# Head-major staging layout in DRAM: fewer loads of queries and keys, other stores

## The chip, the cores and the metric

The kernel runs on one core of a Trainium2 chip. The metric is the device time in microseconds of one execution of the whole program. The core has a TensorE (PE) for matmuls and transposes, a VectorE (DVE), a ScalarE (ACT) and a GpSimd (POOL). SyncE (SP) runs no arithmetic here: it waits on semaphores and issues nearly every DMA. The transfers themselves are done by 16 DMA engines, which all queues share.

## The reference

One decoder layer on 1024 tokens of width 1024, all in float32. Cut to what matters:

```python
h = x @ w_in + b_in                       # -> qa, ka, va, qb, kb, vb, qc, z
oa = banded_causal_attention(rope(qa), rope(ka), va, 127, sinks)   # 8 query heads, 2 key heads
ob = dilated_attention(rope(qb), rope(kb), vb)                     # 4 heads, 3 dilations merged
mk, mv = split(mem @ w_mem)                                        # 256 memory tokens
oc = memory_attention(qc, mk, mv)                                  # 4 heads
y = concat([rms(oa), rms(ob), rms(oc)]) * g_branch * silu(z)
x = layer_norm(2 ** 0.25 * x + y @ w_out)
```

Every head has 64 dimensions. Scores are taken from a query split into a high and a low float32r part, against keys whose high and low parts lie in the upper and lower 64 partitions.

## The kernel before, in words

**Projection stage.** The columns of the input projection are cut into nine chunks of 256. Chunk 0 (the values of branch B) is done first, and then 31 jobs follow, one PSUM bank (`wide`, three of them in turn) each: eight of keys and values of branch A, one of memory keys (`mk`), two of memory values, four of branch C's queries (`qc`), four of branch B's keys (`kb`) and twelve of queries (`q`). A matmul of a float32 pair is done as three float32r products (L700 to L702). PE may start job n when DVE has read the bank of job n - 3 (`h_read`, L687).

**Turned jobs.** The jobs `mk`, `qc`, `kb` and `q` (21 in all) come out transposed, with 128 rows of channels and 256 tokens. For `kb` and `q` the weight columns are reordered on the host (`halves_first`), so that the first 128 rows are the first 32 dimensions of all four heads and the next 128 rows are the last 32 dimensions. DVE adds the bias and rotates (`finish_turned`), ACT rounds the high part into `spill[m % 2]` (`turned_hi`, L949), DVE subtracts for the low part (`turned_lo`, L1174 and L1177). `m` counts turned jobs, so there are two spill buffers, and ACT waits in L938 until the stores of turned job m - 2 have landed before it overwrites their buffer.

**Through DRAM.** Rows of four heads have to become per-head tiles of 64 rows, twice over (a copy for the high and one for the low half of the partitions). That is done by a trip through DRAM: SP stores the spill buffer into `mk_spill`, `kb_spill` or `q_spill` (`store_turned`, L553), and loads it back as `k_c`, `k_b` (`load_turned_keys`, L569) or, for each unit of attention, as `q_pair` (`load_queries`, L582 for branch C and L588 for A and B). In DRAM the layout before is half by row by token, as the spill buffer has it.

**Order on SP.** In `block.sync` one loop runs over the jobs: weight chunks first, then the store of this job, the load of the keys of job n - 2, and from job 28 on the load of the queries of unit n - 28. Then come the last queries of the first four units, `mask_b` (L607), and a loop over iterations v: the queries of unit v + 3, gate weights, output weights (`load_wo`, L614), residuals and stores. SP works strictly in this order, so a wait holds up all behind it.

**Attention stage.** 80 units, ten for each block of 128 tokens: four of branch A (two heads each), four of B (one head each), two of C (two heads each). In iteration v PE transposes the probabilities of unit v - 2, takes the scores of unit v - 1 (L805, L806), multiplies gate or output weights as filler (L752 to L754, L777 to L779, L868), and multiplies unit v - 3 with the values (L835). DVE and ACT wait before this stage until the stores of the last two turned jobs have landed (L1309 and L1035), as `prob` lies where `spill` was. Query tiles are in a ring of four (`q_pair`), and a load for unit u waits for the scores of unit u - 4.

Of the kernel before, what the change touches and what calls it, by code (L numbers as in the profile page):

```python
# [33 lines left out]
F32 = mybir.dt.float32  # L34
# [5 lines left out]
P = 128  # L40
SEQ = 1024
DM = 1024
MEM = 256
NB = SEQ // P
NBM = MEM // P
KT = DM // P
HD = 64
HA, GA = 8, 2
HB = 4
HC = 4  # L50
# [8 lines left out]
C = 256  # L59
# [13 lines left out]
GROUP = 4  # L73
# [10 lines left out]
def units():  # L84

    out = []
    for i in range(NB):
        window = min(i + 1, 2)
        a = [("a", i, 2 * j, 2, window) for j in range(HA // 2)]
        b = [("b", i, j, 1, i + 1) for j in range(HB)]  # L90
        c = [("c", i, 2 * j, 2, NBM) for j in range(HC // 2)]
        if i < NB - 1:
            out += [c[0], b[0], a[3], b[1], a[2], b[3], a[1], b[2], a[0], c[1]]
        else:
            out += [a[0], b[0], a[1], b[2], a[2], b[3], a[3], b[1], c[0], c[1]]
    return out


UNITS = units()
# [8 lines left out]
QS = 4  # L108
QUERIES_AT = 28
# [79 lines left out]
def query_heads(u):  # L189

    kind, i, h0, heads, _ = UNITS[u]
    g, h = {"a": divmod(h0, GROUP), "b": (2, h0), "c": (3, h0)}[kind]
    return i, g, slice(h, h + heads)


def key_chunks(u):

    kind, _, _, heads, nk = UNITS[u]
    if kind != "b":
        return [(0, C * (heads - 1) + nk * P)]  # L200
    return [(c, min(c + HALF, nk * P)) for c in range(0, nk * P, HALF)]
# [65 lines left out]
def layer(nc, x, x_t, mem_t, w_qkv, w_gate, w_mem, b_in, sinks, g_branch, w_out, ln_gain, ln_bias,  # L267
          b_turned, ident_d, rope_d, cos_d, sin_d, mask_a_d, mask_b_d, q_spill, kb_spill, mk_spill, out):
    plan = Plan()
    jobs, kinds = plan.jobs, plan.chunks  # L270
    n_jobs, n_units = len(jobs), len(UNITS)

    with ExitStack() as ctx:
        def sem(name):
            return ctx.enter_context(nc.semaphore(name))
# [5 lines left out]
        spilled = [sem(f"spilled{s}") for s in range(2)]  # L281
        turned_keys_in, q_in = sem("turned_keys_in"), [sem(f"q_in{s}") for s in range(QS)]
# [41 lines left out]
        def at(name, shape, dt, offset):  # L324
            return nc.alloc_sbuf_tensor_at(name, shape, dt, offset=offset)
# [7 lines left out]
        def nbytes(*shape):  # L333
            return 4 * int(np.prod(shape))
# [20 lines left out]
        k_b = at("k_b", [P, HB, SEQ], F32R, Region(nbytes(HB, SEQ)).base)  # L355
        k_c = at("k_c", [P, HC, MEM], F32R, Region(nbytes(HC, MEM)).base)
# [23 lines left out]
        spill = [at(f"spill{s}", [P, 2, 2, C], F32R, r_t.base + s * nbytes(SEQ)) for s in range(2)]  # L380
        q_at = r_t.base + nbytes(2 * SEQ)
        q_pair = [at(f"q_pair{s}", [P, 2, 2 * P], F32R, q_at + s * nbytes(2, 2, P)) for s in range(QS)]
# [49 lines left out]
        def f32(ap):  # L432
            return ap.bitcast(F32)
# [27 lines left out]

        rotated = [n for n in plan.turned if kinds[jobs[n][0]][0] in ("kb", "q")]

        def spills(n):

            m = plan.turned.index(n)
            return spilled[m % 2], 32 * (m // 2 + 1)

        def queries(u):

            return q_in[u % QS], sum(32 if UNITS[w][0] == "c" else 64 for w in range(u % QS, u + 1, QS))

        def query_job(u):

            i, g, _ = query_heads(u)
            c = next(c for c, k in enumerate(kinds) if k[3] == g)
            return jobs.index((c, i * P // C))
# [9 lines left out]
        def scores_turn(u):  # L487

            return plan.wide["scores", u, len(key_chunks(u)) - 1]
# [9 lines left out]
        def _(sp):  # L499
# [20 lines left out]
            for k in range(KT):  # L520
                for h in range(2):
                    cols = slice(h * HALF, (h + 1) * HALF)
# [20 lines left out]
            def store_turned(n):  # L543

                c, i = jobs[n]
                kind, m = kinds[c][0], plan.turned.index(n)
                sp.wait_ge(turn_split, m + 1)
                for half in range(2):
                    if kind in ("mk", "kb"):
                        dst = (mk_spill if kind == "mk" else kb_spill[i])[half].rearrange("r (c t) -> r c t", c=2)  # L550
                    else:
                        dst = q_spill[2 * i:2 * i + 2, kinds[c][3], half].rearrange("b r t -> r b t")
                    sp.dma_start(dst, f32(spill[m % 2][:, half, :, :])).then_inc(spilled[m % 2], 16)  # L553

            def load_turned_keys(n):

                c, i = jobs[n]
                sp.wait_ge(*spills(n))
                for half in range(2):
                    for piece in range(2):  # L560
                        cols = slice(piece * C, (piece + 1) * C)
                        if kinds[c][0] == "mk":
                            dst = k_c[piece * HD:(piece + 1) * HD, 2 * half:2 * half + 2, :]
                            src = mk_spill[half, :, cols].rearrange("(h d) t -> d h t", d=HD)
                        else:
                            row = piece * HD + half * HD // 2
                            dst = k_b[row:row + HD // 2, :, i * C:(i + 1) * C]
                            src = kb_spill[i, half, :, cols].rearrange("(h d) t -> d h t", d=HD // 2)
                        sp.dma_start(f32(dst), src).then_inc(turned_keys_in, 16)  # L569

            def load_queries(u):

                i, g, heads = query_heads(u)
                n = heads.stop - heads.start
                if u >= QS:
                    sp.wait_ge(wide_full, scores_turn(u - QS) + 1)
                sp.wait_ge(*spills(query_job(u)))
                for twin in range(2):
                    if UNITS[u][0] == "c":
                        dst = q_pair[u % QS][twin * HD:(twin + 1) * HD, :, :]  # L580
                        src = q_spill[i, g, heads.start // 2].rearrange("(h d) t -> d h t", d=HD)
                        sp.dma_start(f32(dst), src).then_inc(q_in[u % QS], 16)  # L582
                        continue
                    for half in range(2):
                        row = twin * HD + half * HD // 2
                        dst = q_pair[u % QS][row:row + HD // 2, 0:n, :]
                        src = q_spill[i, g, half].rearrange("(h d) t -> d h t", d=HD // 2)[:, heads, :]
                        sp.dma_start(f32(dst), src).then_inc(q_in[u % QS], 16)  # L588

            for n in range(n_jobs):  # L590
                for c in range(4, len(kinds)):
                    if plan.last_job[c - 3] == n:
                        load_chunk(c)
                if plan.last_job[6] == n:
                    for f in range(2):
                        load_gate(f)
                if n in plan.turned:
                    store_turned(n)
                before = n - 2
                if before in plan.turned and kinds[jobs[before][0]][0] in ("mk", "kb"):  # L600
                    load_turned_keys(before)
                if n >= QUERIES_AT:
                    load_queries(n - QUERIES_AT)
            for u in range(n_jobs - QUERIES_AT, QS):
                load_queries(u)
# [51 lines left out]
        def _(pe):  # L657
# [125 lines left out]
            def score(u):  # L783
                kind, i, h0, heads, nk = UNITS[u]
                q = q_pair[u % QS]
                pe.wait_ge(*queries(u))
                if u == 0:
                    pe.wait_ge(h_read, n_jobs)
                    pe.wait_ge(turned_keys_in, 64 * (MEM // C + SEQ // C))
                    last = plan.narrow["keys", len(plan.key_jobs) - 1]  # L790
                    pe.wait_ge(narrow_read[last % 2], last // 2 + 1)
                if u >= 2:
                    pe.wait_ge(probs_ready, u - 1)
                for c, (lo, hi) in enumerate(key_chunks(u)):
                    _, bank = bank_of(wide, plan.wide, ("scores", u, c))
                    for hh in range(heads):
                        h = h0 + hh
                        if kind == "a":
                            dst = bank[:, hh * C:hh * C + nk * P]
                            keys = k_a[:, h // (HA // GA), (i + 1 - nk) * P:(i + 1) * P]  # L800
                        elif kind == "b":
                            dst, keys = bank[:, 0:hi - lo], k_b[:, h, lo:hi]
                        else:
                            dst, keys = bank[:, hh * C:(hh + 1) * C], k_c[:, h, :]
                        pe.matmul(dst, q[:, hh, 0:P], keys, start=True, stop=False)  # L805
                        mm = pe.matmul(dst, q[:, hh, P:2 * P], keys, start=False, stop=True)  # L806
                    mm.then_inc(wide_full, 1)
# [651 lines left out]
```

## Time and profile before

| | |
|---|---|
| median of three runs | 535.26 us (534.63 to 535.97) |
| the profiled execution | 535.26 us |
| its span, first to last instruction | 533.3 us |
| PE busy | 509.3 us, 95% |
| DVE, ACT, POOL busy | 296.1, 250.0, 72.7 us |
| mean granted clock of PE | 0.991 of full |
| DMA packets, data | 49743, 66.14 MB |

The span is the core's part of the execution; 1.96 us lie around it. The busy share of an engine is a mean over stages. What a stage is worth is read from who waits for whom in it. "SPq" in a row is the issuing of a DMA by SP, with the time that SP took over it; "to landing" is the time from an issue until its semaphore has all 16 increments. "DMA share" is the busy share of the 16 DMA engines together.

### The profile page before, as it was taken

The numbers are of one execution on the slowest core, as the hardware profiler recorded it, in microseconds if no ns is written. First come the engines' busy times: TensorE is split into PE (matmuls) and PEld (weight loads), VectorE is DVE, ScalarE is ACT, GpSimd is POOL, SyncE is SP. The second block draws the span as 40 slices with busy tenths as digits, with TensorE's granted clock in tenths as the row PEclk, the third lists the DMA queues.
The fourth block names the chain that finished last, engine by engine and source line by source line (L and its number), as shares of the span: only waits on it lengthen the run. The fifth ranks groups of instructions, "written<-read, shape, count | busy, mean of one in ns | idle before, by whom it ended". The sixth has DMA issues, their size and how long they took to land.

```text
span 533.3 us, 9893 instructions
## 1 busy us (share of the span) xinstructions
PE 509.3 (95%) x3560; PEld 469.0 (88%) x3560; DVE 296.1 (56%) x900; ACT 250.0 (47%) x532; POOL 72.7 (14%) x53
## 2 busy tenths in 40 slices
PE   4999999999999979999999989999999999999993
PEld 4999999999999968888888878998889989889982
DVE  4686545466666424434434476665757565565534
ACT  5622212021202045665565588574657465565530
POOL 0000000000000001101111000241414140311415
PEclk9999999999999989999999999999999999999998
DMA  8960553467432443323212576233233324141021
GB/s 291 375 188 13 188 161 111 145 210 216 168 110 80 139 128 110 89 89 101 79 53 91 163 241 214 62 100 97 92 94 91 97 57 139 54 127 41 1 80 79
DMA packets 49743, 66.14 MB, mean 124 GB/s; under 512 B 9248, under 2 KB 39328, under 8 KB 49696
## 3 DMA queue, kind: packets, MB, share of 16 engines
q1 hardware_dynamic: 49120, 64.47, 38.0%
q10 hardware_dynamic: 576, 1.05, 0.6%
q8 instruction: 29, 0.48, 0.4%
q14 instruction: 18, 0.15, 0.1%
HBM read 50.28 MB, written 15.20 MB: 123 GB/s over the span
## 4 chain that ended last, share of the span: by engine, by line
PE 83%; DVE 5%; SPq 4%; DMA 3%; ACT 3%; issue 1%; POOLq 0%; POOL 0%; DVEq 0%; ACTq 0%
PE long_ps L868 15%; PE o_ps L835 11%; PE wide L702 8%; PE wide L700 7%; PE wide L701 7%; PE narrow L817 7%; PE long_ps L777 5%; PE long_ps L778 5%; PE long_ps L779 5%; PE wide L806 4%; PE wide L805 3%; DMA mem_raw<-in_mem_t 2%; ACT prob L1004 1%; SPq L523 1%; PE wide L711 1%; PE wide L713 1%
## 5 line engine op out<-in xcount | busy, mean ns | idle before, releaser
L702 PE MATMUL wide<-x_hi,w_lo 128*128 128x256 f32 x320 | 89.6, 280 | 0.0
L700 PE MATMUL wide<-x_hi,w_hi 128*128 128x256 f32 x320 | 89.4, 279 | 0.2
L701 PE MATMUL wide<-x_lo,w_hi 128*128 128x256 f32 x320 | 89.3, 279 | 0.0
L1004 ACT ACTIVATE prob<-prob,nb 128x256 f32<-128x256 f32 (+7 forms) x96 | 53.0, 583 | 55.7 <-DVE nb L1282 33.3
L1017 ACT ACTIVATE prob_t<-narrow 128x512 f32<-128x512 f32 (+3 forms) x96 | 49.1, 529 | 37.6 <-PE narrow L817 37.2
L949 ACT ACTIVATE spill<-turn 128x512 fp32r<-128x512 f32 x21 | 13.3, 632 | 103.0 <-DVE turn L1162 76.1
L700 PEld LDWEIGHTS wide<-x_hi,w_hi 128*128 128x128 f32 x320 | 59.8, 187 | 0.5 <-issue 0.5
L701 PEld LDWEIGHTS wide<-x_lo,w_hi 128*128 128x128 f32 x320 | 60.2, 188 | 0.0
L702 PEld LDWEIGHTS wide<-x_hi,w_lo 128*128 128x128 f32 x320 | 60.1, 188 | 0.0
L817 PE MATMUL narrow<-ident,prob 128*128 128x128 f32 x328 | 50.7, 279 | 6.9 <-ACT prob L1004 6.5
L1364 POOL TENSOR_TENSOR g_lo<-g_raw,g_hi 128x1024 fp32r<-128x1024 f32 x6 | 14.3, 2387 | 277.1 <-ACT g_hi L954 277.1
L868 PE MATMUL long_ps<-wo_lo,y_hi 128*128 128x512 f32 x128 | 51.7, 404 | 0.0
L868 PE MATMUL long_ps<-wo_hi,y_hi 128*128 128x512 f32 x128 | 51.7, 404 | 0.0
L868 PE MATMUL long_ps<-wo_hi,y_lo 128*128 128x512 f32 x128 | 51.1, 400 | 0.0
L817 PEld LDWEIGHTS narrow<-ident,prob 128*128 128x128 f32 x328 | 38.7, 153 | 9.0 <-ACT prob L1004 8.8
L777 PE MATMUL long_ps<-x_hi,g_hi 128*128 128x512 f32 x112 | 44.8, 400 | 0.0
L778 PE MATMUL long_ps<-x_lo,g_hi 128*128 128x512 f32 x112 | 44.2, 394 | 0.0
L779 PE MATMUL long_ps<-x_hi,g_lo 128*128 128x512 f32 x112 | 44.1, 394 | 0.0
L1373 POOL TENSOR_TENSOR y_lo<-zt,y_hi 128x256 fp32r<-128x256 f32 (+1 forms) x24 | 22.1, 920 | 154.7 <-ACT y_hi L1062 154.7
L835 PEld LDWEIGHTS o_ps<-v_b,prob_t 128*128 128x128 f32 x288 | 37.1, 191 | 2.7
L1299 DVE RECIPROCAL rden<-o_ps 128x1 f32<-128x1 f32 (+1 forms) x48 | 8.0, 168 | 55.4 <-PE o_ps L835 55.4
L1272 DVE CUSTOM_DVE_ANT_0 prob<-wide,mask_a 128x256 f32<-128x256 f32 (+1 forms) x64 | 23.6, 406 | 22.2 <-PE wide L806 22.2
(148 smaller groups left out, 1177.4 us busy)
## 6 DMA issues: line engine op xcount, KB each, us to landing
q_spill<-spill SPq DMA_DIRECT2D x32, 256.0 KB, 2.5
q_pair<-q_spill SPq DMA_DIRECT2D x128, 64.0 KB, 1.9
w_raw<-in_w_qkv SPq DMA_DIRECT2D x12, 512.0 KB, 5.2
x_raw<-in_x_t SPq DMA_DIRECT2D x16, 256.0 KB, 7.9
g_raw<-in_w_gate SPq DMA_DIRECT2D x8, 512.0 KB, 3.5
q_pair<-q_spill SPq DMA_DIRECT2D x32, 128.0 KB, 2.8
q_pair<-q_spill SPq DMA_DIRECT2D x128, 32.0 KB, 1.8
wo_raw<-in_w_out SPq DMA_DIRECT2D x8, 512.0 KB, 4.2
```

What stands on the lines that cost most here:

```text
L700: pe.matmul(dst, w_hi[s][:, k, f], t_hi[:, k, cols], start=(k == 0), stop=False)
L701: pe.matmul(dst, w_hi[s][:, k, f], t_lo[:, k, cols], start=False, stop=False)
L702: mm = pe.matmul(dst, w_lo[s][:, k, f], t_hi[:, k, cols], start=False, stop=(k == KT - 1))
L777: pe.matmul(dst, g_hi[f % 2][:, k, :], x_hi[:, k, cols], start=(k == 0), stop=False)
L778: pe.matmul(dst, g_hi[f % 2][:, k, :], x_lo[:, k, cols], start=False, stop=False)
L779: mm = pe.matmul(dst, g_lo[f % 2][:, k, :], x_hi[:, k, cols], start=False, stop=(k == KT - 1))
L817: t = pe.transpose(bank[:, j * P:(j + 1) * P], prob[u % 2][:, col:col + P], ident[:, :])
L835: mm = pe.matmul(o_ps[:, at_col:at_col + VW], prob_t[w][:, (n % 4) * P:(n % 4 + 1) * P], v_tile(u, t, hh), start=(n == mine[0][0]), stop=( ...
L868: mm = pe.matmul(long_ps[half][:, :], y, w[:, k, half * HALF:(half + 1) * HALF], start=(k == 0 and p == 0), stop=(n == half_done[half]))
L1004: e = act.activation(prob[s][:, cols], src, ACT.Exp, bias=nb[:, r, hh:hh + 1])
L1017: act.activation(prob_t[w % 4][:, 0:size], bank[:, 0:size], ACT.Copy).then_inc(narrow_read[n % 2], 1)
L1272: ttr = dve.tensor_tensor_reduce(prob[s][:, cols], bank[:, cols], mask_a[:, (2 - nk) * P:2 * P], 1.0, -3e38, ALU.add, ALU.max, mx[:, s, hh ...
```

## The change

The three DRAM tensors become head-major: head, dimension, token. A store now scatters rows to their heads, so that a load is one strided block of 64 rows for each half of the partitions.

- Stores. For `mk` and `kb` two DMAs a job as before, for `mk` into two whole heads each, for `kb` into 32 rows of each of the four heads. For `qc` and `q` four DMAs a job instead of two: one for each half and block of 128 tokens.
- Loads of keys: two DMAs a job instead of four.
- Loads of queries: two DMAs a unit instead of four for branches A and B, two as before for C.
- The waits follow the counts: `spill_parts` says how many DMAs a store has; `q_in` counts 32 a unit; `turned_keys_in` 32 a job.
- The added condition `n - QUERIES_AT < n_jobs - QUERIES_AT` always holds, and the two empty lists are not used.

```diff
+        def spill_parts(n):
+            return 2 if kinds[jobs[n][0]][0] in ("mk", "kb") else 4
+
         def spills(n):
             m = plan.turned.index(n)
-            return spilled[m % 2], 32 * (m // 2 + 1)
+            return spilled[m % 2], sum(16 * spill_parts(before) for before in plan.turned[m % 2:m + 1:2])
...
                 sp.wait_ge(turn_split, m + 1)
+                rows = HD if kind in ("mk", "qc") else HD // 2
                 for half in range(2):
+                    if rows == HD:
+                        where = slice(2 * half, 2 * half + 2), slice(0, HD)
+                    else:
+                        where = slice(0, GROUP), slice(half * rows, (half + 1) * rows)
                     if kind in ("mk", "kb"):
-                        dst = (mk_spill if kind == "mk" else kb_spill[i])[half].rearrange("r (c t) -> r c t", c=2)
-                    else:
-                        dst = q_spill[2 * i:2 * i + 2, kinds[c][3], half].rearrange("b r t -> r b t")
-                    sp.dma_start(dst, f32(spill[m % 2][:, half, :, :])).then_inc(spilled[m % 2], 16)
+                        dst = (mk_spill if kind == "mk" else kb_spill[i])[where]
+                        sp.dma_start(dst, f32(spill[m % 2][:, half, :, :])).then_inc(spilled[m % 2], 16)
+                        continue
+                    for b in range(2):
+                        dst = q_spill[2 * i + b, kinds[c][3]][where]
+                        sp.dma_start(dst, f32(spill[m % 2][:, half, b, :])).then_inc(spilled[m % 2], 16)
...
+                for piece in range(2):
+                    sp.dma_start(f32(dst[piece * HD:(piece + 1) * HD]),
+                                 src[:, :, piece * C:(piece + 1) * C].rearrange("h d t -> d h t"))\
+                      .then_inc(turned_keys_in, 16)
...
+                for half in range(2):
+                    sp.dma_start(f32(q_pair[u % QS][half * HD:(half + 1) * HD, 0:n, :]),
+                                 q_spill[i, g, heads].rearrange("h d t -> d h t"))\
+                      .then_inc(q_in[u % QS], 16)
...
-    q_spill = nc.dram_tensor("q_spill", (NB, 4, 2, P, 2 * P), F32, kind="Internal").ap()
-    kb_spill = nc.dram_tensor("kb_spill", (SEQ // C, 2, P, 2 * C), F32, kind="Internal").ap()
-    mk_spill = nc.dram_tensor("mk_spill", (2, P, 2 * MEM), F32, kind="Internal").ap()
+    q_spill = nc.dram_tensor("q_spill", (NB, 4, GROUP, HD, 2 * P), F32, kind="Internal").ap()
+    kb_spill = nc.dram_tensor("kb_spill", (SEQ // C, HB, HD, 2 * C), F32, kind="Internal").ap()
+    mk_spill = nc.dram_tensor("mk_spill", (HC, HD, 2 * MEM), F32, kind="Internal").ap()
```

## Rows read from the trace of the kernel before

**Rows 1.** The page: busy time, share of the span, instructions.

```profile
PE 509.3 (95%) x3560; PEld 469.0 (88%) x3560; DVE 296.1 (56%) x900; ACT 250.0 (47%) x532; POOL 72.7 (14%) x53
```

**Rows 2.** Waits of PE: us in total, times, longest.

```profile
PE long_ps L672 <- ACT x_hi L919: 6.8, 1, 6.8
PE narrow L817 <- ACT prob L1004: 6.5, 7, 2.8
```

**Rows 3.** Waits of SP's queue, same columns.

```profile
SPq L588 <- PE wide L806: 107.3, 57, 3.1
SPq L553 <- DVE spill L1177: 60.2, 16, 7.2
```

**Rows 4.** The chain that ended last, at the handover: start us, us, what.

```profile
184.60 0.38 SPq L553
...
185.03 2.65 DMA q_spill<-spill
...
187.89 0.70 DVE nb L1254
...
189.59 1.11 PE narrow L817 x4
```

**Rows 5.** Timeline at the handover: start us, us, engine, line, operation [idle before].

```profile
184.60 0.89 SPq L553 DMA_DIRECT2D q_spill<-spill  x2
185.54 3.83 SPq L588 DMA_DIRECT2D q_pair<-q_spill  x8
189.41 0.42 SPq L607 DMA_DIRECT2D mask_b<-in_mask_b  x1
...
193.44 0.29 DVE L1266 CUSTOM_DVE_ANT_0 prob<-wide,mask_b 128x128 f32<-128x128 f32 x1 [4.86 <-DMA mask_b<-in_mask_b]
```

**Rows 6.** Tile q_spill: issue duration ns min/median/max.

```profile
L588 SPq DMA_DIRECT2D q_pair<-q_spill x256: 309/423/1615, 181.5 to 477.8; - x128
L553 SPq DMA_DIRECT2D q_spill<-spill x32: 359/430/2061, 77.8 to 185.0; - x32
L582 SPq DMA_DIRECT2D q_pair<-q_spill x32: 573/598/666, 174.6 to 485.8; - x32
```

**Rows 7.** Stretches: bounds, length, busy time of each engine, PEclk, DMA share, GB/s.

```profile
99.80:122.70 22.90, 22.90 (x197) 22.90 (x196) 13.74 (x31) 4.43 (x6) 0.00 (x0) 1.00 0.55 179
122.70:185.00 62.30, 62.30 (x515) 61.59 (x515) 38.55 (x89) 10.76 (x15) 0.00 (x0) 1.00 0.41 136
162.00:168.00 6.00, 6.00 (x54) 6.00 (x52) 4.13 (x9) 1.77 (x3) 0.00 (x0) 1.00 0.27 90
100.00:106.00 6.00, 6.00 (x53) 6.00 (x52) 3.02 (x7) 0.63 (x1) 0.00 (x0) 1.00 0.23 87
156.40:162.00 5.60, 5.60 (x50) 5.60 (x50) 3.02 (x7) 1.39 (x2) 0.00 (x0) 1.00 0.27 94
137.50:138.50 1.00, 1.00 (x11) 1.00 (x10) 0.40 (x2) 0.51 (x1) 0.00 (x0) 1.00 1.04 414
135.00:135.50 0.50, 0.50 (x7) 0.50 (x6) 0.00 (x0) 0.00 (x0) 0.00 (x0) 1.00 0.97 332
```

**Rows 8.** Timeline, first query jobs: ACT's rounding (two of sixteen), a store, a later rounding.

```profile
121.03 0.63 ACT L949 ACTIVATE spill<-turn 128x512 fp32r<-128x512 f32 x1 [3.12 <-DVE turn L1162]
126.69 0.63 ACT L949 ACTIVATE spill<-turn 128x512 fp32r<-128x512 f32 x1 [5.02 <-DVE turn L1162]
...
122.77 0.90 SPq L553 DMA_DIRECT2D q_spill<-spill  x2
...
132.34 0.63 ACT L949 ACTIVATE spill<-turn 128x512 fp32r<-128x512 f32 x1 [5.02 <-DVE turn L1162]
```

**Rows 9.** The chain and ACT's timeline at the first output weights.

```profile
306.40 0.34 SPq L588
...
308.17 3.93 DMA wo_raw<-in_w_out
...
312.13 1.15 ACT L1039 ACTIVATE wo_hi<-wo_raw,g_col 128x1024 fp32r<-128x1024 f32 x1 [0.43 <-DMA wo_raw<-in_w_out]
```

More of the change, by code:

```diff
@@ L462, in layer @@
         rotated = [n for n in plan.turned if kinds[jobs[n][0]][0] in ("kb", "q")]
+        def spill_parts(n):
+            return 2 if kinds[jobs[n][0]][0] in ("mk", "kb") else 4
         def spills(n):
             m = plan.turned.index(n)
-            return spilled[m % 2], 32 * (m // 2 + 1)
-        def queries(u):
-            return q_in[u % QS], sum(32 if UNITS[w][0] == "c" else 64 for w in range(u % QS, u + 1, QS))
+            return spilled[m % 2], sum(16 * spill_parts(before) for before in plan.turned[m % 2:m + 1:2])
         def query_job(u):
@@ L558, in load_turned_keys @@
                 sp.wait_ge(*spills(n))
[L559 to L569, printed above, removed]
+                if kinds[c][0] == "mk":
+                    src, dst = mk_spill, k_c[:, :, :]
+                else:
+                    src, dst = kb_spill[i], k_b[:, :, i * C:(i + 1) * C]
+                for piece in range(2):
+                    sp.dma_start(f32(dst[piece * HD:(piece + 1) * HD]),
+                                 src[:, :, piece * C:(piece + 1) * C].rearrange("h d t -> d h t"))\
+                      .then_inc(turned_keys_in, 16)
             def load_queries(u):
@@ L577, in load_queries @@
                 sp.wait_ge(*spills(query_job(u)))
[L578 to L588, printed above, removed]
+                for half in range(2):
+                    sp.dma_start(f32(q_pair[u % QS][half * HD:(half + 1) * HD, 0:n, :]),
+                                 q_spill[i, g, heads].rearrange("h d t -> d h t"))\
+                      .then_inc(q_in[u % QS], 16)
+            stored_turns, loaded_keys = [], []
             for n in range(n_jobs):
@@ L601, in _ @@
                     load_turned_keys(before)
-                if n >= QUERIES_AT:
+                if n >= QUERIES_AT and n - QUERIES_AT < n_jobs - QUERIES_AT:
                     load_queries(n - QUERIES_AT)
@@ L785, in score @@
                 q = q_pair[u % QS]
-                pe.wait_ge(*queries(u))
+                pe.wait_ge(q_in[u % QS], 32 * (u // QS + 1))
                 if u == 0:
                     pe.wait_ge(h_read, n_jobs)
-                    pe.wait_ge(turned_keys_in, 64 * (MEM // C + SEQ // C))
+                    pe.wait_ge(turned_keys_in, 32 * (MEM // C + SEQ // C))
                     last = plan.narrow["keys", len(plan.key_jobs) - 1]
```

## The prediction

> **What bounds the kernel now.** I read the page's busy shares first, then PE's waits, the chain of waits, SP's waits, and last the stretches of the projection stage with their DMA share. PE is busy in 95% of the span [rows 1]. Its own waits sum to little, and none names a query or key load: the two largest are 6.8 us at the start and 6.5 us in seven waits for probabilities [rows 2]. So through the projection stage PE sets the pace, one turned job in 126.69 - 121.03 = 5.66 us [rows 8]. SP is far from busy: it spends 107.3 us waiting for scores before query loads, and 60.2 us waiting for DVE before stores [rows 3]. A shorter issue mostly lengthens these waits. There are two places where a DMA of this change's kind is on the chain. One is the handover from projection to attention: the last store is issued at 184.60, its second DMA lands 2.65 us after 185.03, and only then DVE takes the first maximum at 187.89 and PE goes on at 189.59 [rows 4], after its longest wait inside the kernel, 2.8 us [rows 2]. The other is at the first output weights, where query loads stand ahead of `wo_raw` on SP, and ACT waits 0.43 us for it [rows 9].
>
> **The change part by part.**
>
> **Issues.** Stores go from 2 x 21 = 42 DMAs to 5 x 2 + 16 x 4 = 74. Key loads go from 20 to 10, query loads from 64 x 4 + 16 x 2 = 288 to 160. An issue takes 309 ns at the least for 32 rows of 1 KB (a B load), 423 as the median of A's and B's loads together (A's have 64 rows), 598 ns for 128 rows (a C load), 430 for a store [rows 6]. An A unit therefore goes from 4 x 0.43 = 1.7 us of SP to 2 x 0.60 = 1.2, a B unit from 4 x 0.33 = 1.3 to 2 x 0.43 = 0.86, a query store from 0.9 to some 1.7. The query loads' saving lies under the 107.3 us that SP waits anyway [rows 3] and is worth nothing, but for the two places named. At the output weights `wo_raw` can come some 0.5 us sooner, of which ACT's wait lets through at most 0.43 [rows 9]; I take -0.4. If the cover were gone, this would be worth 0.45 us a unit at most. The key loads (ten issues fewer) have no wait behind them. The new semaphore counts and the always-true condition cost nothing: they change constants.
>
> **The last store, if a store is spread as before.** Its last DMA is issued two issues later, 184.60 + 3 x 0.43 = 185.89 instead of 185.03, and has half the bytes. Landing between 2.0 and 2.65 us later, it gives 187.9 to 188.5 instead of 187.68: +0.2 to +0.9; I take +0.5. `mask_b` would be issued at 184.60 + 1.7 + 1.2 + 0.86 = 188.4 instead of 189.41 [rows 5]; DVE waits 4.86 us for it, but PE's next transposes were not waiting, so it is worth 0. Net of both places: +0.1.
>
> **The shape of the stores.** This is what I think decides. Before, both sides of a store have 128 rows as their slowest dimension. Now a `kb` or `q` store has 128 partitions on one side, but on the other 4 heads by 32 rows, and these 4 lie 64 rows apart, so that they can't be read as one run of 128. (`mk` and `qc` go into two whole heads, which are one contiguous run of 128 rows; they stay as they were.) A DMA is cut into shares once, when it is issued, for both sides alike. If the cut is made on the outermost dimension, a `kb` or `q` store can be cut into 4 shares and not 16, and four DMA engines do all of it. No row of before has an outer dimension under 32, so the trace can't show whether this is so; the bounds are 16 engines (+0.1, above) and 4 engines (below). The rows nearest in number, the loads of 32 rows, say nothing against it, as 32 too can be cut in 16.
>
> The Trainium skill, "DMA: Bandwidth & Descriptors", section on why a DMA increments its semaphore by 16, states the rule for the number of engines k: the largest k up to 16 that divides the slowest non-1 dimension of both sides. By it these stores take k = 4, and their loads stay at 16.
>
> The price with four engines. In 162 to 168 and in 156.4 to 162 the only traffic is one query store of 512 KB: 0.27 x 6.00 x 16 = 25.9 and 0.27 x 5.60 x 16 = 24.2 engine-us, so 25.0, or 49 ns for each of 512 packets. A `kb` store, 256 packets of 2 KB: 0.23 x 6.00 x 16 = 22.1 engine-us [rows 7]. That an engine can't go much faster is seen at 135.0, where a store's and a load's packets come at 0.97 busy and 332 GB/s, 21 GB/s an engine, while 4 KB packets reach 414 GB/s at 137.5 [rows 7]. On four engines a query store is 25.0 / 4 = 6.25 us long and a `kb` store 5.5 us. The first is over the 5.66 us of a job, and the other traffic must pass too. So the four engines become the bound from the first `kb` store on:
> - 99.8 to 122.7: 0.55 x 22.9 x 16 = 202 engine-us, of which 4 x 22.1 = 88 are `kb` stores; the rest, 114, is 7.1 us on every engine. On the four: 22.1 + 7.1 = 29.2 us instead of 22.9.
> - 122.7 to 185.0: 0.41 x 62.3 x 16 = 409, of which 11 query stores are 275; the rest is 8.4 us on every engine. On the four: 68.8 + 8.4 = 77.2 us instead of 62.3.
> - the last store: 6.25, and 1.1 us that a landing takes beside its packets (2.65 less 25.0 / 16).
> The last landing is at 99.8 + 29.2 + 77.2 + 6.25 + 1.1 = 213.5 instead of 187.7, that is +25.8 us. The backlog reaches PE thus: ACT may round into a spill buffer only when the store two jobs back has landed. From an issue (122.77) to that rounding (132.34) there are 9.57 us [rows 8], and 6.25 + 1.1 fit in only while the backlog is under 2.2 us. After that ACT waits, DVE's low part waits behind it, and with it the reading of the next PSUM bank; PE runs at most two banks ahead and stops. The four engines never run dry: with two spill buffers, when one store lands the other is in the queue for 6.25 us, while the next takes 122.77 - 121.03 = 1.74 us from rounding to issue [rows 8]. PE's handover wait moves with the last landing, and what follows it is as before.
>
> Sum: 535.26 (the profiled execution's own time, equal to the median) + 25.8 at the handover - 0.4 at the output weights = 560.7 us.
>
> **The rivals.**
> 1. *Spread as before.* All stores go over 16 engines: 535.26 + 0.5 - 0.4 = 535.4. For it: nothing in the trace shows a share other than even. Against it: the outer dimensions of the two sides differ for the first time. Not slower; decided by whether a query store still lands 2.5 us after its issue.
> 2. *Four engines, but they keep pace.* A packet would cost less when twelve engines are silent. At 40 ns a query store is 128 x 0.040 = 5.1 us and, with 8.4 us of other traffic, 12 of them take 70 us where 62.3 + 2.7 are there. Mostly the last landing is late: 5.1 + 1.1 + about 4 of backlog and issue, from 184.6 to 194.5 or so, less what is there now: +5 to +7, 541. Against it: 332 GB/s is below 414, so the common memory path was not what held these packets back.
> 3. *The issues count.* SP's fewer query issues bring `mask_b` and the output weights forward, and both reach PE: 0.4 + 1.0 - 0.5, or 534.4, and with more than these two about 533.5. Against it: 107.3 us of SP's waiting, and PE's waits name no load.
> Upwards the forecast has room too: at 55 ns a packet the same sum gives 24.5 + 7.1, 77 + 8.4, 7.0 + 1.1, so 224 and +36 (571), and a PE that stops in each job may be granted a lower clock for a part of it.
>
> **How the numbers follow.** Forecast 0.72 (own range 548 to 576), rival 1 0.17, rival 2 0.08, rival 3 0.03. Less than 0.3%, 1.6 us, can't be told from no change. Rival 1 is nearly all "same", the forecast and rival 2 are slower: faster 0.04, same 0.15, slower 0.81. The range has to hold 8 in 10: the forecast's own and rival 2 hold some 0.7 of the whole, so it is stretched down to take in rival 1 (535.0) and a little up, to 580.
>
> **What would show it.** The landing of `q_spill` and `kb_spill` stores, 2.5 and 2.4 us by the page before, should be 7 us and more; ACT's rounding L949 should wait for DMA `q_spill` instead of DVE; PE should wait in jobs for DVE's reads (L1153 to L1157); the last store should land near 213; from there to the end the length should be as before, less 0.4. The mean DMA share over 122.7 to the handover should fall while four engines are full, as the same engine-us are spread over a longer time. If stores land in 2 to 3 us, the forecast is wrong, and the time is 535.4.

## The result and the profile after

The changed kernel takes 552.62 us (median of four runs, 550.84 to 553.05), the kernel before 534.94 beside it: a ratio of 1.032, interval 1.029 to 1.035, or some 17 us more. Forecast were 560.7 us with a range of 535 to 580. The profiled execution of the changed kernel took 550.91 us, its span is 549.0, 15.7 more than before. Profiled executions can differ in PE's pace at the same granted clock (last section); these two have the same, 5.66 us a job.

The page of the changed kernel: the chain by engine and line (before, PE alone was 83% of it), and the DMA issues with KB and us to landing.

```profile
PE 69%; DMA 12%; SPq 7%; DVE 6%; ACT 4%; issue 1%; POOLq 0%; POOL 0%; DVEq 0%; ACTq 0%
PE long_ps L866 14%; PE o_ps L833 11%; DMA q_spill<-spill 9%; PE narrow L815 7%; PE long_ps L775 5%; PE long_ps L776 4%; PE long_ps L777 4%; PE wide L698 4%; PE wide L700 3%; PE wide L804 3%; PE wide L699 3%; SPq L560 3%; PE wide L803 3%; DMA mem_raw<-in_mem_t 2%; ACT prob L1002 2%
...
q_pair<-q_spill SPq DMA_DIRECT2D x96, 128.0 KB, 2.7
q_spill<-spill SPq DMA_DIRECT2D x64, 128.0 KB
```

A store of queries is now 9% of the chain. Lines are shifted by a few: L947 is the rounding that was L949, L560 the query store that was L553, L583 the query load that was L582 or L588. Waits of the changed kernel (us in total, times, longest), the answer to [rows 2] and to what bounded ACT:

```profile
ACT spill L947 <- DMA q_spill<-spill: 51.4, 10, 7.3
ACT spill L947 <- DMA kb_spill<-spill: 9.1, 1, 9.1
DVE nb L1252 <- DMA q_spill<-spill: 10.7, 1, 10.7
PE narrow L815 <- ACT prob L1002: 11.2, 7, 7.6
PE wide L803 <- DMA q_pair<-q_spill: 9.5, 1, 9.5
```

ACT's rounding waits for stores ten times and once for a store of keys; before it never did. The timeline of ACT in the changed kernel, against [rows 8], shows the pace (start us, us, [idle before]):

```profile
120.76 0.63 ACT L947 ACTIVATE spill<-turn 128x512 fp32r<-128x512 f32 x1 [3.12 <-DVE turn L1160]
130.48 0.63 ACT L947 ACTIVATE spill<-turn 128x512 fp32r<-128x512 f32 x1 [9.09 <-DMA kb_spill<-spill]
137.85 0.63 ACT L947 ACTIVATE spill<-turn 128x512 fp32r<-128x512 f32 x1 [6.74 <-DMA q_spill<-spill]
...
159.32 0.63 ACT L947 ACTIVATE spill<-turn 128x512 fp32r<-128x512 f32 x1 [7.30 <-DMA q_spill<-spill]
164.77 0.63 ACT L947 ACTIVATE spill<-turn 128x512 fp32r<-128x512 f32 x1 [4.81 <-DMA q_spill<-spill]
...
191.99 0.63 ACT L947 ACTIVATE spill<-turn 128x512 fp32r<-128x512 f32 x1 [4.81 <-DMA q_spill<-spill]
```

The rounding of the second query job is at 130.48, where it was at 126.69 [rows 8]: 3.8 us late at once, behind the keys' stores. SP is held up too, which the prediction had not reckoned with. The four issues of the first query store take it 8.11 us, where two took 0.90 [rows 8]:

```profile
122.50 8.11 SPq L560 DMA_DIRECT2D q_spill<-spill  x4
```

By the sixth job, 159.32 for some 149.3 before, the lag is 10.0 us. From 164.77 to 191.99 there are five jobs in 27.22 us, 5.44 us a job, with a wait for a store in each. That is the stores' own pace, a little faster than PE's 5.66, so the lag falls to 8.8 us.

The chain at the handover in the changed kernel, against [rows 4]:

```profile
193.37 0.55 SPq L560
...
193.96 0.78 SPq L560
...
194.78 1.27 SPq L560
...
196.10 7.87 DMA q_spill<-spill
...
204.18 0.70 DVE nb L1252
...
205.88 0.47 PE narrow L815
```

The last store's last DMA is issued at 196.10 and lands 7.87 us later. The first maximum comes at 204.18 instead of 187.89: +16.3 us. From it to the end of the span there are 344.8 us (before, 345.4). So the loss lies in the projection stage and its handover. PE idles 9.46 + 7.61 us there, where it idled 2.85:

```profile
192.71 0.58 PE L803 MATMUL wide<-k_c,q_pair 128*128 128x256 f32 x1 [9.46 <-DMA q_pair<-q_spill]
205.88 1.11 PE L815 MATMUL narrow<-ident,prob 128*128 128x128 f32 x4 [7.61 <-ACT prob L1002]
...
184.00:212.00 28.00, 11.68 (x38) 9.40 (x38) 6.58 (x18) 4.73 (x10) 0.00 (x0) 0.63 0.39 122
...
168.00:174.00 6.00, 6.00 (x54) 6.00 (x53) 3.57 (x10) 1.58 (x2) 0.00 (x0) 1.00 0.27 96
```

The last two lines are stretches (columns as in [rows 7]). In 184 to 212 PE had idled, and the granted clock over it is 0.63, between the two levels of 1.2 and 2.4 GHz. The DMA share is 0.39: engines that are far from full on the mean, and yet the last store's last DMA takes 7.87 us. Over 168 to 174, with hardly anything but query stores, the share is 0.27. Four engines that moved one packet after the other would give 4 / 16 = 0.25. The share adds up the durations of packets, and those of one engine overlap a little.

### The profile page after: what moved, and what is told of

The parts are those of the page before. It is cut to its first block, busy times and chain, and to the rows that moved or that the text cites. A ratio compares the mean times of both kernels' runs of the same rounds, so it can differ in the third digit from the quotient of the medians.

```text
span 549.0 us, 9787 instructions
## 1 busy us (share of the span) xinstructions
PE 511.0 (93%) x3560; PEld 470.1 (86%) x3560; DVE 296.3 (54%) x900; ACT 249.4 (45%) x532; POOL 72.7 (13%) x53
## 4 chain that ended last, share of the span: by engine, by line
PE 69%; DMA 12%; SPq 7%; DVE 6%; ACT 4%; issue 1%; POOLq 0%; POOL 0%; DVEq 0%; ACTq 0%
PE long_ps L866 14%; PE o_ps L833 11%; DMA q_spill<-spill 9%; PE narrow L815 7%; PE long_ps L775 5%; PE long_ps L776 4%; PE long_ps L777 4%; PE wide L698 4%; PE wide L700 3%; PE wide L804 3%; PE wide L699 3%; SPq L560 3%; PE wide L803 3%; DMA mem_raw<-in_mem_t 2%; ACT prob L1002 2%
## 5 line engine op out<-in xcount | busy, mean ns | idle before, releaser
L947 ACT ACTIVATE spill<-turn 128x512 fp32r<-128x512 f32 x21 | 13.3, 632 | 112.0 <-DMA q_spill<-spill 51.4
L776 PE MATMUL long_ps<-x_lo,g_hi 128*128 128x512 f32 x112 | 45.3, 405 | 0.0
L1371 POOL TENSOR_TENSOR y_lo<-zt,y_hi 128x256 fp32r<-128x256 f32 (+1 forms) x24 | 22.1, 921 | 153.1 <-ACT y_hi L1060 153.1
```

Source lines behind the costliest of these rows:

```text
L776: pe.matmul(dst, g_hi[f % 2][:, k, :], x_lo[:, k, cols], start=False, stop=False)
```

## The experiments

Theory 1 is the prediction's: a DMA is cut in as many shares as the outermost dimensions of both sides have in common, 4 for 128 partitions against 4 heads. Theory 2: the issues on SP are the cost, 32 more for stores. Theory 3: the addresses in DRAM are, as rows of a store are scattered over far-apart heads.

### split16: four issues a query store, nothing else

```diff
-                        dst = q_spill[2 * i:2 * i + 2, kinds[c][3], half].rearrange("b r t -> r b t")
-                    sp.dma_start(dst, f32(spill[m % 2][:, half, :, :])).then_inc(spilled[m % 2], 16)
+                    for b in range(2):
+                        dst = q_spill[2 * i + b, kinds[c][3], half]
+                        sp.dma_start(dst, f32(spill[m % 2][:, half, b, :])).then_inc(spilled[m % 2], 16)
```

> The kernel before with each query store issued as four DMAs (one for each half and block of tokens) instead of two; layout and loads as before, so every store has one run of 128 rows on both sides. Theory 1 (the store is cut by the outermost dimension, and 4 heads give four DMA engines): nothing but the last store lands later, 0.2 to 0.9 us; 535.4. Theory 2 (the 32 more issues on SP are the cost): about 550. Theory 3 (the addresses in DRAM, rows of a store scattered over far-apart heads, are the cost): 535.

Measured: 535.82 us against 534.52, ratio 1.001 (0.998 to 1.003). The 32 issues more cost nothing that can be measured. Theory 2 falls. The chain of this kernel shows more than the expectation had: after the last store it does not go over the store's landing but over eight query issues and the mask. PE waits 0.77 us for the probabilities behind that mask, which it did not before.

```profile
184.75 0.34 SPq L556
185.13 0.43 SPq L556
185.61 0.45 SPq L556
186.10 0.44 SPq L556
186.59 0.45 SPq L591
...
190.36 4.42 DMA mask_b<-in_mask_b
194.80 0.29 DVE prob L1269
```

### pad4: a row of padding between heads

```diff
+            def by_head(rows):
+                return rows.rearrange("(h d) t -> h d t", h=GROUP)[:, 0:HD // 2, :]
...
+                        dst = by_head(kb_spill[i, half])
...
+                        dst = rows[0:P] if kind == "qc" else by_head(rows)
...
-    q_spill = nc.dram_tensor("q_spill", (NB, 4, 2, P, 2 * P), F32, kind="Internal").ap()
+    q_spill = nc.dram_tensor("q_spill", (NB, 4, 2, P + GROUP, 2 * P), F32, kind="Internal").ap()
```

> As split16, but in DRAM one row of padding follows each head's 32 rows in kb_spill and q_spill, so that the four heads of a kb or q store are no longer one run: 128 rows against 4 x 32. Counts of DMAs, bytes and packets, and addresses within a few KB, are those of split16. Theory 1: as slow as the changed kernel, 550 to 553, ACT's rounding waits for stores, 5.4 us per job late in the stage. Theories 2 and 3: as split16, 535.

Measured: 552.48 us, ratio 1.034 (1.031 to 1.038), the time of the changed kernel; split16, from which it differs by these rows of padding alone, was at 1.001. ACT's rounding in pad4:

```profile
164.96 0.63 ACT L960 ACTIVATE spill<-turn 128x512 fp32r<-128x512 f32 x1 [4.81 <-DMA q_spill<-spill]
170.41 0.63 ACT L960 ACTIVATE spill<-turn 128x512 fp32r<-128x512 f32 x1 [4.81 <-DMA q_spill<-spill]
```

These are 5.45 us a job, the pace of the changed kernel (5.44). Layout half by row, loads of 32 rows, and still all of the loss: neither the loads nor the head-major order are its cause. That the four heads are not one run of 128 rows suffices.

### pair2: two heads a store

```diff
+                        for pair in range(2):
+                            two = slice(2 * pair, 2 * pair + 2)
...
+                                dst = q_spill[2 * i + b, kinds[c][3], two, where[1]]
+                                sp.dma_start(dst, f32(spill[m % 2][pair * HD:(pair + 1) * HD, half, b, :]))\
+                                  .then_inc(spilled[m % 2], 16)
```

> The changed kernel with each kb and q store cut into DMAs of two heads (64 partitions against 2 x 32 rows): twice the issues, same bytes and packets. Theory 1: only two engines share a store; with the 42.5 ns a packet that the changed kernel shows (5.44 us for 128), a query job takes 10.9 us, a kb job about 11: 99.8 + 4 x 11 + 7.1 + 11 x 10.9 + 8.4 + 10.9 + 1.1 = 291 for the last landing, +87 on the changed kernel: about 638. Theory 2: 4 more issues a job at 0.35 us, under a job's 5.66 us: 551 to 556. Theory 3: as the changed kernel, 551.

Measured: 635.27 us, one run, where theory 1 had 638 and theories 2 and 3 under 556. Its roundings late in the stage, and PE's waits:

```profile
210.00 0.63 ACT L960 ACTIVATE spill<-turn 128x512 fp32r<-128x512 f32 x1 [10.26 <-DMA q_spill<-spill]
...
264.46 0.63 ACT L960 ACTIVATE spill<-turn 128x512 fp32r<-128x512 f32 x1 [10.27 <-DMA q_spill<-spill]
...
PE wide L711 <- DVE turn L1168: 35.9, 8, 7.3
PE wide L816 <- DMA q_pair<-q_spill: 29.9, 1, 29.9
PE narrow L828 <- ACT prob L1015: 22.6, 8, 18.0
```

Five jobs in 54.46 us are 10.89 a job, twice 5.44: half as many engines, half the pace. In both cases each engine moves a packet of 1 KB every 42.5 ns (5.44 us / 128, 10.89 us / 256). And all eight DMAs of a job went through the same two engines, or the pace would have been the better for having more of them. The Trainium skill, "DMA: Bandwidth & Descriptors", section "Why a DMA increments its semaphore by 16 and not by 1", says that a DMA issued from SP or ACT runs on the lowest-numbered k of the 16 engines. The trace agrees in the count, by the 5.44 and the 10.89 us, and in that one DMA after another takes the same engines; their numbers no run here shows.

### heads16: one head a store, addresses as in the changed kernel

```diff
+                        for h in range(GROUP):
+                            rows_in = slice(h * rows, (h + 1) * rows)
...
+                                dst = q_spill[2 * i:2 * i + 2, kinds[c][3], h, where[1]].rearrange("b r t -> r b t")
+                            sp.dma_start(dst, f32(spill[m % 2][rows_in, half, :, :])).then_inc(spilled[m % 2], 16)
```

> The changed kernel with each kb and q store cut into one DMA a head (32 partitions against 32 rows, for q with both blocks of tokens in one): layout, addresses and loads of the changed kernel, 8 issues a job. Theory 1: 32 can be cut into 16 shares, so all 16 engines work; 8 issues of 0.35 us fit into a job, and only the last store lands later, by 7 x 0.36 - 0.43 = 2.1 us less its smaller size: 536 to 537.5. Theory 2: 88 issues more than the changed kernel has: over 551. Theory 3: 551, as nothing of the addresses changes.

Measured: 537.22 us, ratio 1.004 (1.002 to 1.007). The same rows go to the same addresses, by more and smaller DMAs, and 15 of the 17 us are back. Theory 3 falls. Theory 2 falls once more: this kernel has 72 issues more than the changed one (the expectation's 88 was miscounted). What is left is the eight issues one after the other at the handover: the last store's last DMA is issued at 188.87 and lands 2.05 us later, where before it was 185.03 and 2.65 [rows 4], +3.2 us.

### kb_only4 and q_only4: the two kinds of store alone

Both are heads16 with one kind of store put back to the changed kernel's form:

```diff
-                    if kind in ("kb", "q"):
+                    if kind in ("q",):        # kb_only4; q_only4 has ("kb",)
```

> The changed kernel with only its four kb jobs stored as 128 against 4 x 32; the q stores one DMA a head, as in heads16. Theory 1, by the four engines' backlog: 22.1 + 7.1 = 29.2 us of work in the 22.9 us of the kb jobs, so 6.3 us too late at 122.7, then drained, as a query job leaves its engines idle most of its time: a rounding or two waits for kb stores, PE hardly, and the handover is that of heads16: 537 to 538. Rival (a store spread over few engines disturbs all other transfers from then on): half of the changed kernel's loss or more, 543 or over.

Measured: 537.01 us, ratio 1.005 (1.002 to 1.008), no more than heads16. One rounding waits 9.5 us for a `kb` store and a later one 4.8 us for a query store, and by 155.09, against 154.95 before, ACT is on time again: the backlog is there and drains.

> The other part alone: kb stores one DMA a head, q stores as 128 against 4 x 32. Theory 1, with the 5.44 us a job that the changed kernel shows: from 122.7 on 12 x 5.44 = 65.3 us of stores, 8.4 of other traffic and 1.1 for the landing end at 197.5, 9.8 us after the 187.7 of before: 544 to 545. With kb_only4 it should not add up to the 17 us of both, as the kb backlog of some 6 us only costs where the q stores leave no time to drain it. Rival (each of the stores costs its own share, twelve of sixteen in q): 535 + 0.75 x 17 = 548.

Measured: 547.66 us, ratio 1.025 (1.022 to 1.029), about 13 us. That lies 3 us above what I worked out for theory 1, at the number of its rival, so the total alone doesn't decide. The parts speak for theory 1: 0 and 13 don't add up to the 17 of both, as a fixed share a store would, and kb_only4, where the rival had 543 or over, is no slower than heads16. Of the 3 us some 2 are found. The last landing is at 199.3, where the sum had 197.5. From the first query store's issue at 123.23 to it there are 76.1 us; 12 x 5.44 + 1.1 are 66.4 of them, which leaves 9.7 us in which the four engines moved other data or nothing, where I had 8.4; the other 0.5 us is the later start. What makes the rest isn't shown.

### mixed: the loads of the change with stores over 16 engines

In DRAM the rows of a head's two halves alternate, so a store is one strided run of 128 rows and a load one run of 64. A permutation of the 64 dimensions, the same for queries and keys, leaves the scores' sums as they are.

```diff
+                    elif kind == "kb":
+                        dst = kb_spill[i].rearrange("h (d two) (c t) -> two (h d) c t", two=2, c=2)[half]
...
+                        dst = block.rearrange("b h (d two) t -> two (h d) b t", two=2)[half]
```

> The change's loads without its stores' shape: in DRAM the two halves of a head lie row by row in turn, so that a kb or q store is one strided run of 128 rows (16 engines, two DMAs a job, as before) and a load is one run of 64 rows (as in the changed kernel). Branch A's keys get the same order of dimensions, by columns permuted on the host and by strided operands in the rotation; the scores are the same sums. Theory 1: no store waits; query issues fall from 288 to 160 and only the output weights' wait on the path gains: -0.4, 534.5. Rival (SP's issues count in more places, mask_b at the handover among them): 533.5 or less.

Measured: 533.64 us, ratio 0.998 (0.995 to 1.001). The interval holds both expectations and no change. At the handover SP issues four query loads here where it issued eight, and the mask 1.3 us sooner than in [rows 5].

```profile
184.62 0.87 SPq L558 DMA_DIRECT2D q_spill<-spill  x2
185.53 2.56 SPq L581 DMA_DIRECT2D q_pair<-q_spill  x4
188.14 0.58 SPq L603 DMA_DIRECT2D mask_b<-in_mask_b  x1
...
192.77 0.29 DVE L1263 CUSTOM_DVE_ANT_0 prob<-wide,mask_b 128x128 f32<-128x128 f32 x1 [4.33 <-DMA mask_b<-in_mask_b]
```

The profiled span is 531.8 us against 533.3, but that decides nothing: over 185 to 200 the granted clock was 1.00 here and 0.89 in the trace of before. PE idled more, 2.69 us before the first probabilities and 0.67 before those behind the mask, where it had idled 2.85. Whether the fewer loads brought the higher clock, no run shows.

### mixed_hand and before_hand: the handover without its wait

```diff
-        prob = [at(f"prob{s}", [P, SEQ], F32, r_t.base + s * nbytes(SEQ)) for s in range(2)]
+        prob = [at(f"prob{s}", [P, SEQ], F32, r_t.base + (1 - s) * nbytes(SEQ)) for s in range(2)]
...
+                if n == n_jobs - 1:
+                    sp.wait_ge(h_read, n_jobs)
+                    sp.dma_start(mask_b[:, :], mask_b_d).then_inc(mask_b_in, 16)
...
-            for n in plan.turned[-2:]:
-                act.wait_ge(*spills(n))
+            act.wait_ge(*spills(plan.turned[-2]))
...
+                    dve.wait_ge(*spills(plan.turned[-1]))
```

> mixed, and the handover without its wait: prob0 lies on the spill buffer of the last but one turned job, DVE waits for the last store only before unit 1, and mask_b is issued before the last store instead of after the loads of units 2 and 3. If the handover's wait is on the path with its lower clock behind it, PE's 2.85 us go and some 0.5 to 1 us of slow matmuls: 531 to 532. Rival (the wait only moves, to the mask or the last store before unit 1): 534.

> The kernel before with only the three edits of the handover (prob0 on the other spill buffer, DVE's wait for the last store moved to unit 1, mask_b ahead of the last store), stores and loads as before. If the gain of mixed_hand is the handover's: PE's 2.85 us and the slow matmuls behind them go, 0.990 to 0.994 of before. If it came from the fewer query loads: 0.998 or more.

> mixed_hand once more, beside before_hand on one chip. If the loads of 64 rows still bring something once the handover's wait is gone, they bring the output weights' wait, 0.4 us, or less than a measurement can tell: within 0.3% of before_hand.

Measured: mixed_hand 529.60 us, ratio 0.990 (0.985 to 0.994), and once more 529.47, 0.991 (0.988 to 0.994); before_hand 530.08, 0.992 (0.989 to 0.995). Both gain more than mixed_hand's expectation had (531 to 532). By before_hand the three edits of the handover are worth 4.3 us: 2.85 of idle PE, and 1.5 that fit the slow matmuls behind it, as the granted clock over 185 to 200 was 0.89. They were made together, so what each brings isn't shown. The loads of 64 rows on top bring nothing that can be told apart, 529.47 against 530.08. The waits of PE in before_hand, where the longest for probabilities falls from 2.8 us [rows 2] to 0.9:

```profile
PE narrow L818 <- ACT prob L1005: 3.7, 7, 0.9
...
184.00:200.00 16.00, 16.00 (x88) 13.56 (x87) 6.38 (x28) 8.14 (x21) 0.00 (x0) 1.00 0.57 169
```

The second row is the stretch 184 to 200 of that kernel: PE is busy for all of it, at the full clock.

## Why the prediction came out as it did

- *PE sets the pace in the projection, and only two places put such a DMA on the chain* [rows 2, 4, 9]. This held in the main; split16 and before_hand bear it out. The mask at the handover is a third place (below).
- *The shape decides.* Held. The rows of before could not settle it, as the prediction said; pad4, a few rows of padding, shows it by itself, and pair2 shows the count of engines.
- *The length of a query store on four engines.* This is the term that was mis-sized: 6.25 us forecast, 5.44 measured. It was worked out from a share of 0.27 as 49 ns for each packet [rows 7]. That is how long a packet lasts, and not how often an engine takes one. In the changed kernel the share of 0.27 over 168 to 174 gives 0.27 x 16 x 5.44 / 512 = 46 ns a packet, about the same, but packets of one engine overlap, so one is done every 42.5 ns. Twelve stores at 0.81 us less are 9.7 us, and the landing was forecast at 213.5 and came at 204.0. The row of 135.0, with engines 0.97 busy at 21 GB/s each, was read as the engine's own limit; pad4 and pair2 have 1 KB / 42.5 ns = 24 GB/s. Rival 2 named this direction (40 ns), but gave it 8 in 100 and not the weight of a middle case, and put no backlog of `kb` stores into its sum. The upward case was added up slightly wrong: 224.9 and 572, not 224 and 571.
- *The rest of the sum.* 204.0 less 99.5, less 12 x 5.44 and 1.1, leaves 38.1 us for `kb` stores and other traffic, against 22.1 + 7.1 + 8.4 = 37.6. They were not measured singly; q_only4 has 1.3 us more than the term for other traffic.
- *How it reaches PE.* Half right. ACT and DVE wait as forecast, but PE did not stop in the jobs: a lag of 10 us fits into the two banks that it may run ahead. It stopped after them, 9.46 us before the first scores and 7.61 us before the first probabilities. The first scores need unit 0's query load. SP issues it behind a late store, its second DMA at 186.88 instead of 175.20, and on engines that are behind it lands after 5.8 us instead of 2.9. Stops within jobs came only in pair2, 35.9 us in eight.
- *The engines never run dry.* Held late in the stage, by the pace of 5.44 us. The mean DMA share over the query jobs fell as forecast, from 0.41 [rows 7] to 0.38 over 122.5 to 196.1.
- *The mask is worth 0.* Too simple. In the kernel before, PE never waited for it, so an earlier mask alone gains nothing. But there was hardly any slack: in split16 the mask is issued 0.95 us later and PE waits 0.77, and in mixed, where the matmuls ahead of it ran at the full clock, PE waits 0.67 for a mask issued 1.3 us earlier. "Not waiting now" was read as slack, with no look at how much of it there was.
- *Output weights, -0.4.* Not shown. From the first maximum on the changed kernel is 0.6 us shorter, but ACT still waits for `wo_raw`, 2.04 us at 325.37, and the granted clock in that stretch explains a gain as well: 0.94 over 300 to 330 in the trace of before, 1.00 over 315 to 345 in the changed kernel, and 1.00 over 300 to 330 in split16 too, which has the loads of before.
- *The range* was wide to take in rival 1; the own range of the forecast, 548 to 576, held the time.

## What to carry to other kernels

Before a DMA's layout is changed for fewer or larger loads, write down the outermost dimension of both sides of every transfer, those of the other direction too: 128 against 4 is four engines' work, and a mean DMA share of 0.27 hides four full ones. A layout that keeps the store one strided run (here rows of two halves alternating) gives the same loads without that price. Engine time read from a mean share is the sum of packet durations; a transfer's length on few engines can be shorter. And fewer issues on a queue that waits anyway brought nothing that could be measured; the three edits against the wait at a stage's border, where two buffers share an address, were worth more than 138 issues.

## What the runs showed of the hardware beyond that

When four or two engines store without a pause, each moves 1 KB every 42.5 ns, 24 GB/s (in pair2, 48 GB/s over 240 to 246 for two). In the short bursts over all 16 it was 332 GB/s, 21 an engine [rows 7, at 135.0]. Whether the start and end of a burst or something that the 16 share makes the difference wasn't tried.

PE's pace differs between executions at the same granted clock. In 100 to 120 the first row is the kernel before, with 172 products, the second mixed_hand, with 179:

```profile
100.00:120.00 20.00, 20.00 (x172) 20.00 (x171) 11.04 (x26) 3.79 (x5) 0.00 (x0) 1.00 0.53 174
```

```profile
100.00:120.00 20.00, 20.00 (x179) 20.00 (x178) 13.04 (x30) 4.42 (x6) 0.00 (x0) 1.00 0.57 181
```

The granted clock is 1.00 in both, and a job takes 5.66 or 5.44 us. Why isn't known. The second number happens to be that of a query store on four engines, but they are two things: the changed kernel has 172 products in this stretch like the kernel before, so PE's own pace there was 5.66, and in pair2, with half the engines, a store takes twice the 5.44.
